# Expert gate and up products issued by pairs of tiles: high products of both, turns, low products of both

**Profile.** The page is one execution under the profiler, slowest core; times in us unless marked ns, Lnnn a source line. Parts: engine busy times, 40 slices in busy tenths (PEclk is TensorE's granted clock), DMA queues, the critical chain, the costliest instruction groups (busy, mean ns, idle before and its releaser), DMA issues.

```text
span 2337.5 us, 43428 instructions
## 1 busy us (share of the span) xinstructions
PE 2270.4 (97%) x17660; PEld 2103.9 (90%) x17660; DVE 1584.1 (68%) x2056; ACT 1350.6 (58%) x1932; POOL 431.7 (18%) x298
## 2 busy tenths in 40 slices
PE   7999999999999997999999999999999999999997
PEld 6877777788878896999999999999999999999997
DVE  5444443412134395888888888888888888888884
ACT  6025454423231243777777777777777777777773
POOL 1032211444440171010110110110110110110110
PEclk9999999999999998999999999999999999999998
DMA  8211111233353456988988988988988988988982
GB/s 210 48 35 41 31 31 27 68 85 108 86 170 133 136 145 228 340 297 303 314 297 304 311 299 300 311 300 299 313 298 300 316 297 298 321 296 294 314 299 69
DMA packets 398210, 506.87 MB, mean 217 GB/s; under 512 B 32658, under 2 KB 254505, under 8 KB 398032
## 3 DMA queue, kind: packets, MB, share of 16 engines
q1 hardware_dynamic: 390464, 478.91, 61.5%
q0 software_dynamic: 7568, 25.44, 4.8%
HBM read 478.94 MB, written 25.36 MB: 216 GB/s over the span
## 4 chain that ended last, share of the span: by engine, by line
PE 95%; DVE 2%; DMA 1%; issue 1%; ACT 1%; POOL 0%; DVEq 0%; SPq 0%; POOLq 0%
PE ps L2140 39%; PE ps L1771 24%; PE ps L2146 18%; PE ps L1997 4%; PE ps L1797 2%; PE ps L1929 1%; PE ps L1943 1%; PE ps L1919 1%; PE ps L2181 1%; PE ps L2182 1%; PE ps L2131 1%; PE ps L2133 1%; PE ps L2018 0%; DVE p_sb L1398 0%; PE ps L1787 0%
## 5 line engine op out<-in xcount | busy, mean ns | idle before, releaser
L574 DVE TENSOR_TENSOR w_lo<-raw,w_hi 128x2048 bf16<-128x2048 f32 x380 | 862.3, 2286 | 117.9 <-ACT w_hi L1145 117.9
L1145 ACT ACTIVATE w_hi<-raw 128x2048 fp32r<-128x2048 f32 x384 | 725.6, 1906 | 13.3 <-DMA raw<-in_w_g 9.2
L2140 PE MATMUL ps<-x_hl,w_hi 128*128 128x320 f32 x4096 | 664.2, 314 | 1.4 <-DVE x_hl L1697 1.4
L2140 PEld LDWEIGHTS ps<-x_hl,w_hi 128*128 128x128 f32 x4096 | 603.0, 189 | 1.8 <-DVE x_hl L1697 1.8
L2146 PE MATMUL ps<-x_b,w_lo 128*128 128x160 bf16 x4096 | 336.3, 233 | 0.0
L2140 PE MATMUL ps<-act_hl,w_hi 128*128 128x320 f32 x2048 | 319.8, 312 | 0.0
L2146 PEld LDWEIGHTS ps<-x_b,w_lo 128*128 128x128 bf16 x4096 | 296.6, 98 | 12.5
L2140 PEld LDWEIGHTS ps<-act_hl,w_hi 128*128 128x128 f32 x2048 | 300.7, 188 | 0.0
L1177 ACT ACTIVATE lows<-ps 128x320 f32<-128x320 f32 x256 | 111.8, 437 | 195.0 <-PE ps L2146 194.9
L939 POOL DMA_INDIRECT y_out<-ye_p,idx_scatter x16 | 49.8, 3116 | 743.3 <-DVE ye_s L1685 743.3
L2146 PE MATMUL ps<-act_b,w_lo 128*128 128x160 bf16 x2048 | 162.9, 233 | 0.0
(11 more groups left out here) (272 smaller groups left out, 2677.8 us busy)
## 6 DMA issues: line engine op xcount, KB each, us to landing
raw<-in_w_g SPq DMA_DIRECT2D x64, 2048.0 KB, 8.6
raw<-in_w_u SPq DMA_DIRECT2D x64, 2048.0 KB, 10.7
raw<-in_w_d SPq DMA_DIRECT2D x64, 2048.0 KB, 10.3
m_raw<-in_w_in SPq DMA_DIRECT2D x48, 512.0 KB, 5.0
h_raw<-in_w_in SPq DMA_DIRECT2D x12, 512.0 KB, 4.2
m_w<-in_w_na SPq DMA_DIRECT2D x24, 256.0 KB, 2.8
m_w<-in_w_fo SPq DMA_DIRECT2D x24, 256.0 KB, 2.8
x_in<-in_x SPq DMA_DIRECT2D x10, 512.0 KB, 4.5
```

The costliest lines, as they stand in the source:

```text
L574: engine.tensor_tensor(unit(w_lo, v), raw_half(v), unit(w_hi, v).bitcast(F32), ALU.subtract)\
L1145: act.activation(unit(w_hi, w), raw_half(w), ACT.Copy).then_inc(hi_ready, 1)
L2140: pe.matmul(out, unit(w_hi, v)[:, k, cols], hl[:, k, :, :].rearrange("p a n -> p (a n)"), start=k == 0, stop=False)
```

**Starting point.**

- time, median of 3 runs: 2340.61 us (2338.8 to 2341.66)
- the profiled execution: 2339.35 us, span 2337.5 us
- granted TensorE clock, mean: 0.988
- busy share of the span: PE 97%, DVE 68%, ACT 58%, POOL 18%
- chain that ended last: PE 95%
- gate and up products of one expert (1539.70 to 1594.85): PE busy 55.15 us, DVE 48.71, ACT 42.30; DMA share 0.98, 324 GB/s
- its down product (1594.85 to 1624.01): PE busy 29.16 us, DVE 25.61, ACT 20.12; DMA share 0.76, 262 GB/s

**Task.**

```python
D_MODEL, N_EXPERTS, EXPERT_FF = 1024, 16, 2048

def expert_choice_ffn(h, w_router, w_gate_e, w_up_e, w_down_e):
    """h: (N, D) = one routed set. Each expert picks its top-C tokens."""
    N, D = h.shape
    cap = EC_CAPACITY_FACTOR * N // N_EXPERTS      # 128 of the prompt, 32 of the sample
    aff = jax.nn.softmax((h @ w_router).astype(jnp.float32), axis=-1)
    gates, idx = lax.top_k(aff.T, cap)
    xe = h[idx]

    def one_expert(args):
        xc, wg, wu, wd = args
        a = xc @ wg
        b = xc @ wu
        return (jax.nn.silu(a) * b) @ wd

    ye = lax.map(one_expert, (xe, w_gate_e, w_up_e, w_down_e))
    ye = ye * gates[..., None].astype(ye.dtype)
    return jnp.zeros_like(h).at[idx.reshape(-1)].add(ye.reshape(-1, D))
```

**Patch.** Tiles 1 to 14 are taken in pairs (odd, even), tile 15 alone. Of a pair, the high products of both tiles are issued first, then the last two back-transposes of the expert before (first pair only), then all turns of both tiles, then the low products of both. Before, each tile's turns stood in front of its low products and between their two halves. The waits ahead of a tile's high products are the same. Nothing else of the kernel is changed.

```diff
             for e in range(EXPERTS):
-                for j in range(1, FT):
+                def opened(j):
+
                     if e == 0 and j == 2:
                         pe.wait_ge(first_units, LEAD)
                     if j >= GU_PAIRS:
@@ -2199,18 +2200,21 @@
                     elif e:
                         pe.wait_ge(yT_ready, e * KT - 4 + 2 * j)
                     tile_high(e, j)
+
+                for j in range(1, FT, 2):
+                    tiles = range(j, min(j + 2, FT))
+                    for t in tiles:
+                        opened(t)
                     if j == 1 and e:
                         back(e - 1, KT - 2)
-                    if e + 1 < EXPERTS:
-                        for i in turns_of(j)[:1]:
-                            expert_turn(e + 1, i)
-                    tile_low(e, j, 0)
-                    if j == 1 and e:
                         back(e - 1, KT - 1)
                     if e + 1 < EXPERTS:
-                        for i in turns_of(j)[1:]:
-                            expert_turn(e + 1, i)
-                    tile_low(e, j, 1).then_inc(gu_ready, 1)
+                        for t in tiles:
+                            for i in turns_of(t):
+                                expert_turn(e + 1, i)
+                    for t in tiles:
+                        tile_low(e, t, 0)
+                        tile_low(e, t, 1).then_inc(gu_ready, 1)
```

**Outcome.** Change in run time: +3.2%.

| | before | after |
|---|---|---|
| time, median of 4 runs | 2340.44 us (2338.8 to 2341.66) | 2413.77 us (2411.83 to 2417.31) |
| ratio, 95% interval | | 1.0315 [1.0298, 1.0333] |
| profiled span | 2337.5 us | 2410.0 us |
| one expert, from its down product's start to the next one's (first 14) | 87.27 to 87.29 us | 91.1 to 92.9 us |

A forecast was written before the change was run, and what follows sets the result against it. The prediction took TensorE to bound the expert stage and summed -9 (switches) + 42 (turn 12) + 21 (down product) = +54 us, giving 2394 us, range 2362 to 2415.

The forecast's parts named there:

- TensorE bounds the stage, so each of its waits counts in full.: Expert stage: TensorE is 95% of the chain of waits, so time saved on it and every wait count in full.
- Turn 12 waits 2.8 us, +42 us.: Next expert's turn 12: TensorE stands 2.8 us for VectorE's read of x_f, for 15 experts, +42 us.
- the prediction's earlier turn: Turn 12 stands right behind the high sums of tiles 13 and 14, at about 1588.6 instead of 1589.87.
- its later read: VectorE's read of x_f comes 2.4 us later, less 0.78 us idle before its last split, so near 1591.4.
- The last part of the down product waits 1.3 us for the last tiles' activations (act_hl), +21 us.: Down product's last part: VectorE's chain slides 2.5 us, about 0.7 idle; TensorE stands 1.3 us for 16 experts, +21 us.
- 112 switches from bf16 to fp32 products saved at 0.09 us, -9 us: Gate and up products: 7 pairs in 16 experts remove 112 switches worth 0.09 us each, about -9 us.
- Product banks and weights add no wait.: Expert stage: waits for free product banks and weights keep over 1 us of slack and add nothing.
- A wait costs its own length.: Expert stage, TensorE: every wait counts in full; the sum held only the switches and the two waits.
- The rival: Expert stage: ScalarE's and VectorE's idle time absorbs both slides, only the switches count, 2331 us; chance of faster 0.05.

**Why the prediction was right, and where its sum was short.**

The kernel became slower, by 73 us. The main cause is one wait. Among an expert's gate and up products TensorE also transposes the next expert's tokens, in sixteen turns. Turn 12 writes a PSUM bank that holds the first part of these tokens until VectorE has read it. A tile's products are 16 high ones (fp32) and 16 low ones (bf16). With the high products of tiles 13 and 14 taken together the turn comes earlier, and with the low products of tile 11 put off VectorE's read comes later. TensorE, which had no idle time in this stage before, stood 2.80 us for it in each of 15 experts, 42 us. Behind eleven of these gaps its granted clock was halved for a while, 14 us more. With turns 12 to 15 moved behind tile 15's high products and nothing else changed, the kernel took 2353.6 us and not 2413.8.

Point by point:

- *TensorE bounds the stage, so each of its waits counts in full.* Right. It was busy for 87.27 of 87.27 us of an expert before. Where only tiles 13 and 14 were a pair, waits of 1.08 us (turn 12) and 1.37 us (down product) made each expert 2.48 us longer (89.76 us).
- *Turn 12 waits 2.8 us, +42 us.* Right, 2.80 us measured. It was readable from two rows: before, the read ended at 1589.74 and the turn began at 1589.87, 0.13 us to spare, and the change moves both ends against each other. With the pair of tiles 13 and 14 alone the turn was 1.08 us late, near the 1.1 us that the prediction's earlier turn gives; the other 1.7 us came with the pairs of tiles 1 to 12, near its later read (2.4 less 0.78 us).
- *The last part of the down product waits 1.3 us for the last tiles' activations (act_hl), +21 us.* Right: 1.36 to 1.38 us where the clock had not fallen, 0.8 to 1.3 us where it had. The prediction's own terms (2.5 less 0.7 less 0.41 us) give 1.4 and not 1.3. That half of this wait is VectorE's queue was shown on the kernel with turns 12 to 15 moved behind tile 15's high products: with one read of 0.57 us taken out of the queue ahead of act_hl, the wait fell from 1.15 to 0.59 us and the time from 2353.6 to 2346.0 us.
- *112 switches from bf16 to fp32 products saved at 0.09 us, -9 us* (by these numbers it is -10). Right in sign, too large. Thirty-two high products in a row took 4.77 us against 4.86 for twice 16, as priced, but the price left the low products out: 32 of them took 2.18 us (1614.27 to 1616.45), against 1.07 to 1.08 for each 16 before. That gives back about 0.04 us, so a switch is worth 0.05. The whole kernel agrees: with turns 12 to 15 late an expert took 88.13 us with 1.15 us of waiting in it, so pairing saved 87.28 + 1.15 - 88.13 = 0.30 us of an expert, 5 us in all, 0.04 us a pair.
- *Product banks and weights add no wait.* Right: TensorE's list of waits in the expert stage has neither.
- *A wait costs its own length.* This is what the sum took for granted, and the term that it lacked. Behind eleven of the 2.8 us gaps the granted clock was at 0.5, which is 1.2 GHz and not 2.4, for 3.41 us. With the gap filled by 17 products that do nothing for the output the kernel took 2399.6 us, 14.1 us less, and the clock stayed at 1.0 in this stage. With gaps of 1.1 to 1.4 us alone (turns 12 to 15 late; only tiles 13 and 14 a pair) it stayed there too. The Trainium skill, in "TensorE: Matmul & The Clock Gate", section "What's actually happening", says that a clock gate sets the rate by how busy the engine has been recently, to one of two levels; these traces agree, with 1.0 and 0.5 as the only values. Why four of the fifteen equal gaps were followed by the full clock was not tested.

Without the fallen clock the corrected sum is 42 + 22 - 5 = 59 us (22 is 1.37 us for 15 experts and 1.0 us for the last). The kernel with the gap filled, which is that case, measured 59.1 us above the kernel before. The 14.1 us of the clock bring it to the measured 73. Forecast were 54, so of the 19 us missed 14 are the clock and some 4 the price of a switch. The range reached to 2415 us, and the 2413.8 measured lie 1.2 us inside it: nothing in the sum allowed for the clock, so that the range still held was in part luck.

The rival was that ScalarE's and VectorE's idle time would take up both slides. It failed on the order of their queues. VectorE was idle for parts of the stage, but the read of the first part stands behind two of its weight splits (w_lo) of 2.3 us each. The first waits for ScalarE's part of the same weights (w_hi), and that stands behind the copy of tile 11's low sums, which the pair puts off. So the idle time (1.48 us of ScalarE, 1.21 us of VectorE) lies ahead of the chain and can't be moved behind it. The Trainium skill, in "TensorE: Matmul & The Clock Gate", section "Architectural detail: the array is 16× 32×32, not 1× 128×128", notes that ScalarE and VectorE take their instructions strictly in order; the trace agrees, with the read at 1623.53 and never ahead of the split at 1620.70. That is read from the timeline. No run moved the read of the first part ahead of these splits, though its turns are done by tile 10; whether that would pay is not known.

Pairs without either wait were not reached. With tiles 1 to 10 by pairs and 11 to 15 one by one the kernel took 2341.7 us, ratio 1.0006 [0.9997, 1.0015], where 2336 had been expected: the saving was spent on a wait of 0.32 us at the same turn.

**What to carry to other kernels.**

Before regrouping the bounding engine's work, list every wait in the stage with the time that it has to spare now, and slide both ends of each one: the producer's end and the consumer's place. A wait that doesn't show (here 0.13 and 0.41 us to spare) is the first to bind, and 0.05 us saved per switch can't pay for 2.8 us. When such a gap is expected on TensorE, add the clock behind it to the price, and test it by filling the gap.

**What the runs showed of the hardware.**

- Fifteen gaps of the same 2.8 us, each behind the same work, were followed by half clock eleven times and by full clock four times; the stretches were 3.41 us each in the clock's record and cost about 1.3 us apiece (14.1 us over eleven). The starts of the stretches lie 92.16 us apart or twice that, while the gaps come every 91.2 to 92.5 us, so which gap is hit may hang on where it falls in time; no run tested it. Gaps of 1.1 to 1.4 us had none in the 16 experts of three other kernels.
- A switch from bf16 products to fp32 ones costs about 0.05 us in all: 32 high products in a row take 4.77 us and twice 16 take 4.86, while 32 low ones take 2.18 us and twice 16 take 2.14 to 2.16. At full clock a transpose of 128x128 in fp32 adds 0.11 us to the stream, alone or in a row of four.
